# A fused decoder trunk on one core: the loops over experts and over further chunks written out on every engine, with constant waits in place of registers

**Profiler page.** How to read it: one execution, slowest core, us unless ns; L and a number is a source line. 1 busy time by engine, 2 the same in 40 slices (tenths; PEclk the granted TensorE clock), 3 DMA queues, 4 the chain that set the end, 5 groups by cost and what they waited for, 6 DMA issues and landing times.

```text
span 1340.3 us, 18610 instructions
## 1 busy us (share of the span) xinstructions
PE 1303.6 (97%) x7449; PEld 977.2 (73%) x7449; DVE 790.0 (59%) x802; ACT 628.7 (47%) x560; POOL 6.7 (0%) x8
## 2 busy tenths in 40 slices
PE   8999999999999999999999999999999999999996
PEld 7979999999999788873458884347886346888432
DVE  7965665656799789931069861019982106996100
ACT  5457444343598577720058750027772006874100
POOL 0100000000000000000000000000000000000000
PEclk9999999999999999999999999999999999999999
DMA  8741555455364799989999999999999999999996
GB/s 285 220 126 56 164 161 172 144 193 183 114 213 157 292 413 374 367 319 402 409 410 412 407 412 366 411 409 411 413 407 396 397 409 410 412 407 412 412 408 274
DMA packets 151951, 427.57 MB, mean 319 GB/s; under 512 B 8752, under 2 KB 67760, under 8 KB 137520
## 3 DMA queue, kind: packets, MB, share of 16 engines
q1 hardware_dynamic: 151856, 426.26, 83.9%
HBM read 424.07 MB, written 1.05 MB: 317 GB/s over the span
## 4 chain that ended last, share of the span: by engine, by line
PE 81%; DMA 8%; DVE 4%; ACT 3%; SPq 3%; issue 1%; DVEq 0%; ACTq 0%
PE P L1734 60%; PE P L2181 12%; DMA over_gates_raw<-in_moe_w_gate 5%; PE P L2205 2%; SPq L641 2%; DMA over_xb_raw<-in_moe_w_down 2%; DVE raw_lo L1109 1%; PE P L2089 1%; PE P L2068 1%; DMA raw<-in_w_in_even 1%; PE P L2123 1%; DVE cacc L1156 1%; PE P L1886 1%; ACT whi L959 1%; ACT whi L709 1%
## 5 line engine op out<-in xcount | busy, mean ns | idle before, releaser
L1488 DVE TENSOR_TENSOR raw_lo<-raw,whi 128x2048 fp32r<-128x2048 f32 x84 | 189.7, 2288 | 12.0 <-ACT whi L959 11.5
L1734 PE MATMUL P<-hn_hi,whi 128*128 128x272 f32 (+1 forms) x640 | 185.4, 290 | 3.4 <-DVE hn_lo L1133 1.9
L959 ACT ACTIVATE whi<-raw 128x2048 fp32r<-128x2048 f32 x84 | 160.9, 1918 | 57.2 <-PE P L1734 42.2
L1734 PE MATMUL P<-whi,xe_hi 128*128 128x512 f32 x448 | 179.7, 401 | 7.4 <-DVE over_gates_lo L1488 6.5
L1734 PE MATMUL P<-hn_hi,raw_lo 128*128 128x272 f32 (+1 forms) x640 | 183.7, 287 | 0.0
L1734 PE MATMUL P<-hn_lo,whi 128*128 128x272 f32 (+1 forms) x640 | 183.3, 286 | 0.0
L1734 PE MATMUL P<-whi,xe_lo 128*128 128x512 f32 x448 | 178.2, 398 | 0.0
L1488 DVE TENSOR_TENSOR over_gates_lo<-over_gates_raw,whi 128x2048 fp32r<-128x2048 f32 x72 | 162.9, 2288 | 18.7 <-ACT whi L959 18.1
L1109 DVE TENSOR_TENSOR raw_lo<-raw,whi 128x2048 fp32r<-128x2048 f32 (+4 forms) x71 | 148.0, 2104 | 38.1 <-ACT whi L709 37.9
L959 ACT ACTIVATE whi<-over_gates_raw 128x2048 fp32r<-128x2048 f32 x72 | 137.2, 1917 | 40.6 <-PE P L1734 17.8
L1709 DVE TENSOR_TENSOR hb<-silu,P 128x512 f32<-128x512 f32 (+1 forms) x16 | 10.0, 622 | 220.5 <-PE P L2181 220.5
(11 more groups left out here) (295 smaller groups left out, 1986.9 us busy)
## 6 DMA issues: line engine op xcount, KB each, us to landing
raw<-in_moe_w_up SPq DMA_DIRECT2D x64, 1024.0 KB, 15.4
raw<-in_moe_w_gate SPq DMA_DIRECT2D x64, 1024.0 KB, 14.1
over_gates_raw<-in_moe_w_down SPq DMA_DIRECT2D x64, 1024.0 KB, 16.2
over_gates_raw<-in_moe_w_gate SPq DMA_DIRECT2D x48, 1024.0 KB, 18.0
raw<-in_moe_w_down SPq DMA_DIRECT2D x40, 1024.0 KB, 15.6
over_gates_raw<-in_moe_w_up SPq DMA_DIRECT2D x32, 1024.0 KB, 15.4
over_xb_raw<-in_moe_w_up SPq DMA_DIRECT2D x16, 1024.0 KB, 15.6
raw<-in_ffn_w_gate SPq DMA_DIRECT2D x10, 1024.0 KB, 5.5
```

Source lines behind the costliest of these rows:

```text
L959: act.activation(whi[u % HI][:, :], moe_raw[k % MOE_RAW][:, :], ACT.Copy).then_inc(hi_ready, 1)
L1488: dve.tensor_tensor(moe_lo(k), moe_raw[k % MOE_RAW][:, :], whi[u % HI][:, :].bitcast(F32), ALU.subtract).then_inc(lo_ready, 1)
L1734: last = pe.matmul(dst, lhs, rhs, start=start and n == 0, stop=stop and n == 2)
```

**Starting point.**

| what | value |
|---|---|
| median of three runs | 1342.45 us (1341.25 to 1343.24) |
| the profiled execution, its own time | 1342.15 us |
| its span, first to last instruction | 1340.3 us |
| PE busy | 1303.6 us (97%) |
| DVE busy | 790.0 us (59%) |
| ACT busy | 628.7 us (47%) |
| moved by DMA | 427.57 MB, mean 319 GB/s |

**Computes.**

```python
def moe_swiglu(x, router_w, w_gate, w_up, w_down):
    ...
    top_vals, top_idx = lax.top_k(logits, TOP_K)
    top_w = jax.nn.softmax(top_vals, axis=-1)
    gates = jnp.sum(jax.nn.one_hot(top_idx, N_EXPERTS, dtype=jnp.float32) * top_w[..., None], axis=1)
    y = jnp.zeros_like(xf)
    for e in range(N_EXPERTS):
        y = y + gates[:, e:e + 1].astype(x.dtype) * swiglu(xf, w_gate[e], w_up[e], w_down[e])
```

**Modification.** In each of the four engines' programs the loop of three rounds is written out as six items with constant numbers. The wait values become constants. The loop over further chunks becomes four guarded copies of a large item, the first if `extra > 0`, the second if `extra > 1`, and so on, each guard a branch of its own. The work on the tiles, its order, the buffers and the loads are the same. The register that holds the expert's number for SP's loads stays.

```diff
@@ SP
-            with sp.Fori(0, (NE - 2) // 2) as p:
-                load_expert((p, 1), expert_of(p * 2 + 1))
-                load_expert((p, 2), expert_of(p * 2 + 2))
-            load_expert(NE - 1, expert_of(NE - 1))
+            for n in range(1, NE):
+                load_expert(n, expert_of(n))
             sp.wait_ge(head_ready, 2)
             extra = sp.value_load(head_i[0:1, 0:1], min_val=0, max_val=MAX_EXTRA)
-            with sp.If(extra > 0):
-                with sp.Fori(0, extra) as j:
-                    load_expert(j + NE, expert_of(j + NE))
+            for j in range(MAX_EXTRA):
+                with sp.If(extra > j):
+                    load_expert(NE + j, expert_of(NE + j))
@@ PE (ACT and DVE in the same way)
-            with pe.Fori(0, (NE - 2) // 2) as p:
-                small((p, 1), False)
-                large((p, 2), (p, 1), False, True, True)
+            for p in range((NE - 2) // 2):
+                small(2 * p + 1, False)
+                large(2 * p + 2, (p + 1, 0), False, True, True)
             small(NE - 1, True)
             pe.wait_ge(head_ready, 2)
             extra = pe.value_load(head_i[0:1, 0:1], min_val=0, max_val=MAX_EXTRA)
-            with pe.If(extra > 0):
-                pe.wait_ge(acc_added, 4 * NE)
-                gather(NE, CHUNK)
-                with pe.Fori(NE, extra + NE) as i:
-                    large(i, (i, -NE // 2), False, False, False, whole=True)
+            for j in range(MAX_EXTRA):
+                with pe.If(extra > j):
+                    if j == 0:
+                        pe.wait_ge(acc_added, 4 * NE)
+                        gather(NE, CHUNK)
+                    large(NE + j, (NE // 2 + j, 0), False, False, False, whole=True)
```

More of the change, by code:

```diff
@@ L1083, in _ @@
             large(0, True, False)
-            with act.Fori(0, (NE - 2) // 2) as p:
-                small((p, 1), False)
-                large((p, 2), False, True)
+            for p in range((NE - 2) // 2):
+                small(2 * p + 1, False)
+                large(2 * p + 2, False, True)
             small(NE - 1, True)
@@ L1089, in _ @@
             extra = act.value_load(head_i[0:1, 0:1], min_val=0, max_val=MAX_EXTRA)
[L1090 to L1093, removed]
+            for j in range(MAX_EXTRA):
+                with act.If(extra > j):
+                    if j == 0:
+                        xe_high(NE)
+                    large(NE + j, False, False, whole=True)
         @block.vector
@@ L1696, in large @@
                     turn_low(b, STEPS - 1)
-                    xe_low((b[0], b[1] + 1))
+                    xe_low((b[0] + 1, 0))
                     finish_add(i)
@@ L1715, in _ @@
             large(0, (0, 0), True, True, False)
-            with dve.Fori(0, (NE - 2) // 2) as p:
-                small((p, 1), (p, 0), False)
-                large((p, 2), (p, 1), False, True, True)
+            for p in range((NE - 2) // 2):
+                small(2 * p + 1, (p, 0), False)
+                large(2 * p + 2, (p + 1, 0), False, True, True)
             small(NE - 1, (NE // 2 - 1, 0), True)
@@ L1721, in _ @@
             extra = dve.value_load(head_i[0:1, 0:1], min_val=0, max_val=MAX_EXTRA)
-            with dve.If(extra > 0):
-                xe_low((NE // 2, 0))
-                with dve.Fori(NE, extra + NE) as i:
-                    large(i, (i, -NE // 2), False, False, False, whole=True)
+            for j in range(MAX_EXTRA):
+                with dve.If(extra > j):
+                    if j == 0:
+                        xe_low((NE // 2, 0))
+                    large(NE + j, (NE // 2 + j, 0), False, False, False, whole=True)
         @block.tensor
```

**Outcome.** The kernel now needs 0.6% more time.

The changed kernel takes 1349.59 us (median of five runs, 1349.16 to 1349.96) against 1342.45 us before, a ratio of 1.006 with a 95% interval of 1.0048 to 1.0071: slower by 7 to 8 us. The prediction was 1346.3 us, slower, with a range of 1341.5 to 1352.5. The direction and the mechanism of the loss came out, and so did the size of the gain; the loss was mis-sized, and the gain has a second source that the prediction had costed at nothing.

What follows compares the result with a forecast made beforehand. Weight loads at about 410 GB/s set the pace, except at large items' ends, where PE does. +8.0 for the tail and -4.1 for two round ends on 1342.15 gave 1346.05, stated as 1346.3 us; range 1341.5 to 1352.5.

Steps and rivals of the forecast that it cites:

- the mechanism of the loss: At the program's end: PE's four far branches outlast the stores and make PE end last, 8.0 us more.
- PE's row of guards ends the program: At the block's end: PE's four guards run from 1332.2 to 1348.0, ending at 1348.3 against 1340.3 before.
- each takes 3.94 us: PE's guards at the end: each costs what the single guard before took, 15.8 us for four.
- the loaded one of 6.15: Upper price of a PE guard: 6.15 us, what the loop's branch back takes while weights are loaded.
- Rival (c): PE's later guards: each fetch queues behind the earlier branch's prefetch or the stores, 6.15 us each, 1352.9 us; chance 0.12.
- Code that is far must be fetched: PE's guards: each target lies outside the two-page window and waits for a DMA fetch, so four full branches.
- The gain of 4.1 us: Ends of items 2 and 4: pairs with a branch back are 2.7 and 1.4 us longer, which writing out returns.
- SP's own branch back: SP's loop over items: 6.4 us between two issues, costed at nothing because loads in flight for some 20 us cover it.
- 2.2 + 1.8 = 4 us a round: PE at the loop's branch back: 2.2 us idle plus 1.8 us of slower matmuls, where loads hang on PE.
- The other engines' guards: End of SP, ACT and DVE: SP's four take 20.4 us, hidden with 3.7 us to spare; ACT's and DVE's 2 us.
- Constants in place of registers: Register operations: costed at nothing, under idle time on DVE and ACT, between waiting loads on SP.

Runs made afterwards that it cites:

- run 2: Kernel before with its item loops kept and the further chunks as four guards on every engine: 1354.58 us, ratio 1.0099.
- run 1: Kernel before with all four engines' item loops written out, one guard and its loop over further chunks kept: 1336.64 us, ratio 0.9964.
- run 6: Changed kernel with PE's four guards in a row kept, but nested guards on SP, ACT and DVE: 1348.91 us, ratio 1.0058 to the kernel before.
- run 12: PE's four guards in a row, others' nested, plus three reads of the chunk number before each later PE guard: 1351.79 us, ratio 1.0073 to the kernel before.
- run 7: Changed kernel with PE's four guards each past only one gather, the other engines' guards nested: 1335.85 us, ratio 0.996 to the kernel before.
- run 5: Changed kernel with each guard nested in the body of the one before, on every engine: 1336.18 us, ratio 0.9958 to the kernel before.
- run 3: Kernel before with only PE's item loop written out, further chunks as before: 1340.14 us, ratio 0.9991.
- run 9: Kernel before with SP, ACT and DVE written out, PE's item loop and the one guard kept: 1340.53 us, ratio 0.999.
- run 10: Kernel before with PE, ACT and DVE written out, SP's item loop and the one guard kept: 1339.12 us, ratio 0.9982.
- run 11: Kernel before with PE and SP written out, ACT's and DVE's item loops and the one guard kept: 1337.0 us, ratio 0.9966.
- run 4: Kernel before with each round of items as a loop that runs once, on every engine, further chunks as before: 1336.9 us, ratio 0.9965.

**Why the prediction came out, point by point.**

**PE's row of guards ends the program.** Right, and shown from both sides: four guards without the written out loops cost 13 to 14 us (run 2), the loops without the guards cost nothing and gain (run 1), and the other engines' guards don't matter (run 6).

**The price of a guard.** The term "each takes 3.94 us", 15.8 in all, was mis-sized: the four took 19.2 us (3.51 + 5.80 + 5.10 + 4.78), and small pieces between them. The single row of before was that of a branch with no other just before it. Three more of the kind in a row cost 5.2 us each, which lies between the price taken and the loaded one of 6.15. Rival (c) named this cause but gave it the loaded price; run 12 bears out that it lies in the row, and it isn't the loads: in the changed kernel from 1338 to 1343 us next to nothing moves, and a guard takes over 5 us there.

```profile
1338.00:1343.00 5.00, 0.00 (x0) 0.00 (x0) 0.00 (x0) 0.00 (x0) 0.00 (x0) 0.50 0.05 7
```

This window of the changed kernel ends in its DMA share and GB/s. The error of this term, 3.4 us, is the better part of the 3.9 us by which the forecast for the profiled execution was low (1346.05 against 1349.96).

**Code that is far must be fetched.** Right. It is a far target, not the branch, that costs (run 7), and past the near code more distance adds nothing (run 5); packets of code move inside of the dear guards (run 12). The Trainium skill's rule (Runtime: NRT & Kernel Launch, Instruction fetch mechanics) that a taken branch to code outside of a window of two pages waits for a fetch agrees with both runs. Its figure of about 108 ns for a compare-and-branch (Advanced Engine Details and Errata, Control Flow Timing) doesn't hold here for a far target, and for a near one the runs show 208 to 438 ns.

**The gain of 4.1 us.** The size was right: the last unit lands 3.8 us earlier in the changed kernel, and run 1 gives 4.3 to 4.8 us. It was read from the landings, which carry every engine's part, and so came out although its cause was only half right. The step that failed is the one that gave it to PE's branch whole and "SP's own branch back" at nothing. From the landing of item 2's first unit to that of the last unit it takes, in us:

| kernel | first pair | second pair | rest | together |
|---|---|---|---|---|
| before | 218.28 | 216.95 | 213.00 | 648.23 |
| PE alone written out (run 3) | 215.53 | 217.50 | 213.24 | 646.27 |
| PE alone looped (run 9) | 217.70 | 215.49 | 212.97 | 646.16 |
| SP alone looped (run 10) | 216.49 | 217.63 | 213.39 | 647.51 |
| all written out (run 1) | 215.65 | 215.48 | 212.74 | 643.87 |

In these traces PE's branch costs the first pair about 2 us and the second nothing, and SP's loop costs the second pair 2 us and, in run 10, the first 0.8. The two runs that take away one of them save 2.0 and 2.1 us out of 4.4. Against the kernel before, the timed ratios give each of them less, 1.2 and 1.3 us out of 4.8 (0.9991 and 0.999 against 0.9964); with their intervals, half of the gain is just possible. Put into run 1 by itself, PE's loop costs 3.5 us (run 9) and SP's 2.4 (run 10). So the two losses may cover each other in part, and the shares aren't known to better than 1 or 2 us. Since ACT and DVE looped cost nothing (run 11), the second part is SP's (run 10).

The pairs are those of one execution each. With the loops written out every trace has 215.4 to 215.7 us for both; with loops they vary: run 2, with the same loops as the kernel before, has 216.68 and 217.65 where that one had 218.28 and 216.95.

The idle time warns against reading a stall as a cost. With PE's branch in place and about 2 us of idle time, the loads dip at four ends and not at the other two, and the four are those where the granted clock fell behind the idle time (run 9). By this it is not the 2.2 us of idle time alone that reaches the loads, but that together with the 1.8 us of slow matmuls. The prediction's term for PE, 2.2 + 1.8 = 4 us a round, took the fall of the clock for granted. No run sets the clock by itself, so this is a reading of six places and not an experiment.

How SP's branch costs the loads stays open. At the gap between two issues the rate doesn't fall, as the prediction says (409 and 410 GB/s from 760 to 780 and to 800 us in the kernel before); where the loss shows in the rate is around the end of item 6, long after the last branch back (runs 3 and 10). The page counts more packets of code with SP looped, 33 on the queue below against 26 with all written out. The seven more are 0.06 MB, an estimated 0.14 us at 410 GB/s, too little by themselves.

```profile
q14 instruction: 33, 0.27, 0.1%
```

**The other engines' guards.** Right: hidden, SP's four from 1305.1 to 1320.2 with 9 us to spare before the first store, ACT's and DVE's done by 1333.9. SP's took 15.1 us and not 20.4, because the first lasted only 0.5 us (1305.1 to 1305.6) and the others some 5 us each.

**Constants in place of registers.** On ACT and DVE nothing that run 11 can tell. On PE and SP it wasn't separated from the branch, as the compiler took the registers out of run 4.

**What to carry to other kernels.**

A branch that is hidden now is a price of its own: look on every engine for what a taken branch lasts and when the engine reaches the end, and nest guards that fall together, so that the common case takes one far branch and not one for each chunk. Writing a loop out pays where its branch back hits an engine or a queue that sets the pace of the loads (4 to 5 us here for two rounds), and its guards must not give that back. When a stall is to be blamed for a loss, put the stall alone into a kernel without it, and look at more than one execution: here a part of the loss belonged to another engine, and the stall itself cost the loads only where the clock fell behind it.

**What the runs showed of the hardware.**

- A taken branch on PE costs 0.2 to 0.4 us to code that lies close by, and 3.4 to 4.0 us to code over 500 rows (a weight load and a matmul each) away, with little difference between 513 and 2000 rows.
- Right behind another far branch it costs 4.7 to 5.8 us; with some 2 us or more in between it costs 3.6 to 4.0 us again.
- With weights loading at about 410 GB/s, PE's branch back over some 620 rows lasts 6.0 to 6.2 us (runs 2 and 9).
- In a row of far branches two packets of 16 KB move inside of the third and of the fourth; with 2 us between them one moves inside and one behind (run 12).
- After some 2 us without work PE's granted clock fell in four of six cases; the 32 matmuls behind then took 8.78 us, else 7.09.
- The loops of ACT and DVE together show no cost that the timing can tell, while SP's costs the kernel about 2.4 us.
